# Order of the scan's loads, the last state updates, and half-depth weight units in the out products

**Profile.** One profiled execution on the slowest core, in us unless ns is written; L12 is line 12 of the kernel. 1 busy time (PEld: TensorE's weight loads), 2 busy tenths in 40 slices (PEclk: granted clock), 3 DMA queues, 4 the chain that ended last, 5 costly groups with the idle time before them and its releaser, 6 DMA issues. The chain is left out here.

```text
span 3487.2 us, 47687 instructions
## 1 busy us (share of the span) xinstructions
PE 3279.4 (94%) x18360; PEld 2888.6 (83%) x18360; DVE 1958.4 (56%) x3359; ACT 1000.2 (29%) x2033; POOL 533.8 (15%) x548
## 2 busy tenths in 40 slices
PE   7999999988878999999999799999979999999997
PEld 5665665655677999999999688888869999999996
DVE  5995551337766555445544676664456455445546
ACT  2223442335454311211121242222243111211121
POOL 0010100004443201110111003332222101110110
PEclk7999999999988999999999899999989999999998
DMA  6561111124173211111111212222241111111111
GB/s 264 217 268 42 36 51 40 53 73 112 42 238 94 61 43 37 48 42 42 36 48 42 85 33 63 64 65 67 76 133 49 43 43 36 48 42 42 36 49 55
DMA packets 189173, 257.94 MB, mean 74 GB/s; under 512 B 19580, under 2 KB 165220, under 8 KB 183260
## 3 DMA queue, kind: packets, MB, share of 16 engines
q1 hardware_dynamic: 189020, 255.86, 22.3%
HBM read 231.67 MB, written 24.15 MB: 73 GB/s over the span
## 5 line engine op out<-in xcount | busy, mean ns | idle before, releaser
L1863 PE MATMUL PS<-AHL,WH 128*128 128x384 f32 x3072 | 782.7, 335 | 6.0 <-DVE WL L2212 6.0
L1863 PE MATMUL PS<-Y,WH 128*128 128x384 f32 x3072 | 780.2, 334 | 3.1 <-issue 3.1
L2232 DVE SCALAR_TENSOR_TENSOR XT<-PS,MOD,XT 128x384 f32<-128x384 f32 (+2 forms) x1024 | 495.1, 514 | 224.1 <-PE PS L1863 223.5
L1863 PEld LDWEIGHTS PS<-AHL,WH 128*128 128x128 f32 x3072 | 557.3, 189 | 6.6 <-DVE WL L2212 6.6
L1863 PEld LDWEIGHTS PS<-Y,WH 128*128 128x128 f32 x3072 | 554.6, 188 | 4.2 <-issue 3.7
L1863 PE MATMUL PS<-AHL,WL 128*128 128x384 f32 x1536 | 514.6, 335 | 0.0
L1863 PE MATMUL PS<-Y,WL 128*128 128x384 f32 x1536 | 513.1, 334 | 0.0
L2219 DVE TENSOR_TENSOR AHL<-SQ,AHL 128x384 fp32r<-128x384 f32 x192 | 157.2, 819 | 430.7 <-ACT AHL L1968 430.7
L2146 POOL TENSOR_TENSOR SQ<-RT 128x384 f32<-128x384 f32 x192 | 179.8, 937 | 1319.5 <-ACT RT L1963 1300.1
L1957 ACT ACTIVATE WH<-WU 128x1024 fp32r<-128x1024 f32 x128 | 135.5, 1059 | 729.8 <-DMA WU<-in_wff 729.8
L608 PE MATMUL PS<-HT,WR 128*128 128x384 f32 x960 | 322.2, 493 | 14.9 <-PEq L531 10.3
(11 more groups left out here) (359 smaller groups left out, 4426.8 us busy)
## 6 DMA issues: line engine op xcount, KB each, us to landing
WU<-in_wff SPq DMA_DIRECT2D x128, 512.0 KB, 3.6
XT<-in_wmod SPq DMA_DIRECT2D x13, 2048.0 KB, 9.3
F<-in_wmod SPq DMA_DIRECT2D x9, 2048.0 KB, 9.2
OWR<-in_wslots SPq DMA_DIRECT2D x24, 768.0 KB, 5.1
WR<-in_wslots SPq DMA_DIRECT2D x8, 2048.0 KB, 8.6
PW<-in_wslots SPq DMA_DIRECT2D x24, 512.0 KB, 4.4
OWOR<-in_wslots SPq DMA_DIRECT2D x24, 512.0 KB, 4.3
EB<-cum_rows SPq DMA_DIRECT2D x36, 256.0 KB, 4.4
```

Source lines behind the costliest of these rows:

```text
L1863: mm = nc.tensor.matmul(out, wt(w), x, start=(n == 0 and i == 0), stop=(n == len(terms) - 1 and i == 2))
L2232: ins = nc.vector.scalar_tensor_tensor(out=x, in0=PS[:, 3 + j % 4, a - c * TC:e - c * TC], scalar=MOD[:, l, 40 + b, cond:cond + 1], in1=x, ...
```

**Starting point.**

| | before |
|---|---|
| median of 3 runs | 3481.57 us |
| profiled execution, its own time | 3488.92 us |
| its span | 3487.2 us |
| TensorE busy | 3279.4 us, 94% |
| VectorE busy | 1958.4 us, 56% |
| ScalarE busy | 1000.2 us, 29% |
| GpSimd busy | 533.8 us, 15% |
| mean granted TensorE clock | 0.965 |

**Computes.**

```python
def rmsnorm(x, g):
    y = xf * lax.rsqrt(jnp.mean(xf * xf, axis=-1, keepdims=True) + RMS_EPS)
    return (y * g.astype(jnp.float32)).astype(x.dtype)

def step(h, inp):                       # ssd_scan, one chunk
    ...
    y = jnp.einsum('bijgr,bjgrp->bigrp', wts, xc)
    y = y + jnp.einsum('bign,bgrpn->bigrp', Cc, h) * jnp.exp(cum)[..., None]
    w_end = jnp.exp(cum[:, -1:] - cum) * dtc
    h = h * jnp.exp(cum[:, -1])[..., None, None] + jnp.einsum('bjgn,bjgr,bjgrp->bgrpn', Bc, w_end, xc)
    return h, y

# layer 0: mix = concat([attention, rmsnorm(y_ssd * silu(z), norm_g)]) @ w_out_even      (1536 x 1024)
# layer 1: mix = mlstm_out @ w_out_odd                                                  (1024 x 1024)
# each:    x = x + gate * mix;  x = x + gate2 * sqrelu_mlp(modulate(x, norm_ffn, shift2, scale2))
```

**Patch.** In the scan, the first skip load goes ahead of the rows and states, the other two behind the rows of step 2 and 3, each with a semaphore of its own; and the state is no longer updated in the last two steps (`NU = NS - 2`). In the out products two tiles form a pair that is computed from two units, each with half the row blocks of both tiles' weights; a unit has as many bytes as one before. The waits for Y in layer 1 are cut in two by halves. The norm's operations are put at tiles by a table, `norm_at`, its mean and root one tile later, and the square sums behind a whole pair. Two splits of Y in layer 1 are moved.

```diff
@@ -1430,6 +1431,7 @@
         ZROW = at_word("zero_row", 39424, [P, 512], F32R)
         steps = [(0, 0), (1, 0)] + [x for t in range(8) for x in ((0, 1 + t), (1, 8 - t))]
         NS = len(steps)
+        NU = NS - 2
 
         def state(n):
             return (HC if n < 2 else HS)[:, steps[n][0], :]
@@ -1455,16 +1457,22 @@
                         sp.dma_start(EB[r, n % 3, :].rearrange("p (q i) -> p q i", q=KD), src.unsqueeze(0).broadcast_to((64, KD, P)))\
                           .then_inc(inter_spread[n % 3].sem, 16)
 
+                def skip_load(c):
+                    sp.dma_start(YL[c][:, :, :], skip_spill[:, c, :, :]).then_inc(skip_in[c].sem, 16)
+
                 rows_in(0)
                 pairs_in(0)
+                skip_load(0)
+                pairs_in(1)
+                rows_in(1)
                 for d in range(2):
                     sp.dma_start(HS[:, d, :], ssd0[:, d, :]).then_inc(state_in[d].sem, 16)
-                pairs_in(1)
-                rows_in(1)
                 pairs_in(2)
-                for c in range(NC):
-                    sp.dma_start(YL[c][:, :, :], skip_spill[:, c, :, :]).then_inc(skip_in[min(c, 1)].sem, 16)
                 for n in range(3, NS):
+                    if n == 4:
+                        skip_load(2)
+                    if n == 5:
+                        skip_load(1)
                     if n in (4, 5):
                         sp.wait_ge(state_added.sem, state_added.at(2 * (n - 3)))
                         sp.dma_start(o_ssd[:, n - 4, :], HC[:, n - 4, :]).then_inc(state_out.sem, 16)
@@ -1499,10 +1507,10 @@
                 inputs(0)
                 inputs(1)
                 carry(0)
-                for n in range(NS):
-                    if n + 1 < NS:
+                for n in range(NU):
+                    if n + 1 < NU:
                         carry(n + 1)
-                    if n + 2 < NS:
+                    if n + 2 < NU:
                         inputs(n + 2)
 
             @block.tensor
@@ -1630,8 +1638,9 @@
                     dve.wait_ge(inter_ready.sem, inter_ready.at(n + 1))
                     e = EB[:, n % 3, :]
                     nc.vector.tensor_tensor(e, e, PS[:, 4:6, :].rearrange("p b n -> p (b n)"), ALU.mult).then_inc(inter_scaled.sem, 1)
-                    if n in (0, 3):
-                        dve.wait_ge(skip_in[n // 3].sem, skip_in[n // 3].at(16 + 16 * (n // 3)))
+                    if n in (0, 3, 6):
+                        c = {0: 0, 3: 2, 6: 1}[n]
+                        dve.wait_ge(skip_in[c].sem, skip_in[c].at(16))
                     dve.wait_ge(inter_scaled.sem, inter_scaled.at(n + 1))
                     y = y_of_tile(steps[n][1])
                     nc.vector.tensor_tensor(y, y, e.rearrange("p (q i) -> p q i", q=8), ALU.add).then_inc(inter_added.sem, 1)
@@ -1693,24 +1703,29 @@
             return YR[c][:, (KD + k) * TC:(KD + k + 1) * TC]
 
 
-        def out_weights(sp, kk, n):
+        def out_weights(sp, kk, u):
 
             nw = 3 if kk == y_even else 4
-            b, s = n % KD, n % nw
+            pair, half, s = u // 2 % 4, u % 2, u % nw
             if kk == 12:
-                slot = S_OUTE + b // 2 if b < 4 else S_MORE + b // 2 - 2
-                src = wslots[slot, :, 0:3072].rearrange("p (k n) -> p k n", k=kk)[:, :, b % 2 * P:(b % 2 + 1) * P]
+                slot = S_OUTE + pair if pair < 2 else S_MORE + pair - 2
+                src = wslots[slot, :, 1536 * half:1536 * half + 1536]
+                dst = OWR[s][:, :]
             else:
-                src = wslots[S_OUTO + b // 4, :, :].rearrange("p (k n) -> p k n", k=kk)[:, :, b % 4 * P:(b % 4 + 1) * P]
-            if n >= nw:
-                sp.wait_ge(out_done.sem, out_done.at(n - nw + 1))
-            raw = OWR if kk == y_even else OWOR
-            sp.dma_start(raw[s][:, 0:kk * P].rearrange("p (k n) -> p k n", k=kk), src).then_inc(out_raw[s].sem, 16)
+                src = wslots[S_OUTO + pair // 2, :, :].rearrange("p (k n) -> p k n", k=kk)[:, 4 * half:4 * half + 4, pair % 2 * 256:pair % 2 * 256 + 256]
+                dst = OWOR[s][:, :].rearrange("p (k n) -> p k n", k=4)
+            if u >= nw and (u - nw) % 2 == 0:
+                sp.wait_ge(out_used.sem, out_used.at((u - nw) // 2 + 1))
+            elif u >= nw:
+                sp.wait_ge(out_done.sem, out_done.at(u - nw + 1))
+            sp.dma_start(dst, src).then_inc(out_raw[s].sem, 16)
 
 
         def out_and_mlp(l, kk):
 
             NW = NC * KD
+            norm_at = {(1, 4): (0, 2), (1, 5): (2, 4), (1, 6): (4, 6), (1, 7): (6, 8), (2, 0): (8, 11), (2, 1): (11, 14), (2, 2): (14, 16),
+                       (2, 4): (16, 18), (2, 5): (18, 20), (2, 6): (20, 22), (2, 7): (22, 24)}
             nops = [(c, k, a, e, cond) for c in range(NC) for k in range(KD) for a, e, cond, tc in SEGS if tc == c]
             first_op = [min(m for m, o in enumerate(nops) if o[0] == c) for c in range(NC)] + [len(nops)]
             RB = SM[:, 0:T]
@@ -1818,24 +1833,35 @@
 
                 @block.tensor
                 def _(pe):
-                    def out_tile(n):
+                    def out_pair(n):
+
                         c, b = n // KD, n % KD
-                        pe.wait_ge(out_low.sem, out_low.at(n + 1))
-                        if n >= 4:
-                            pe.wait_ge(out_added.sem, out_added.at(n - 3))
-                        for k in range(kk):
-                            if l == 0 and b == 0:
-                                if k < 4:
-                                    pe.wait_ge(attn_low.sem, 4 * c + k + 1)
-                                elif c == 0 and k % 2 == 0:
-                                    pe.wait_ge(mix_low.sem, mix_low.at(k // 2 - 1))
-                                else:
-                                    pe.wait_ge(mix_low_pool.sem, mix_low_pool.at(k // 2 - 1 if c == 0 else 8 * c + k - 7))
-                            high, low = (W[n % NB][:, s, k * P:(k + 1) * P] for s in range(2))
-                            for i, (w, y) in enumerate(((high, y_high(kk, c, k)), (high, y_low(kk, c, k)), (low, y_high(kk, c, k)))):
-                                mm = nc.tensor.matmul(PS[:, 3 + n % 4, 0:TC], w, y, start=(k == 0 and i == 0),
-                                                      stop=(k == kk - 1 and i == 2))
-                        mm.then_inc(out_done.sem, 1)
+                        for half in range(2):
+                            u = n + half
+                            pe.wait_ge(out_low.sem, out_low.at(u + 1))
+                            if l == 1 and b == 0:
+                                pe.wait_ge(mix_low.sem, mix_low.at((5, 7, 9)[c] if half else (1, 5, 7)[c]))
+                                pe.wait_ge(mix_low_pool.sem, mix_low_pool.at((3, 9, 15)[c] if half else (3, 7, 13)[c]))
+                            for e in range(2):
+                                if half == 0 and n + e >= 4:
+                                    pe.wait_ge(out_added.sem, out_added.at(n + e - 3))
+                                for k in range(half * kk // 2, (half + 1) * kk // 2):
+                                    if l == 0 and b == 0 and e == 0:
+                                        if k < 4:
+                                            pe.wait_ge(attn_low.sem, 4 * c + k + 1)
+                                        elif c == 0 and k % 2 == 0:
+                                            pe.wait_ge(mix_low.sem, mix_low.at(k // 2 - 1))
+                                        else:
+                                            pe.wait_ge(mix_low_pool.sem, mix_low_pool.at(k // 2 - 1 if c == 0 else 8 * c + k - 7))
+                                    a = (k - half * kk // 2) * 256 + e * P
+                                    high, low = (W[u % NB][:, s, a:a + P] for s in range(2))
+                                    for i, (w, y) in enumerate(((high, y_high(kk, c, k)), (high, y_low(kk, c, k)), (low, y_high(kk, c, k)))):
+                                        mm = nc.tensor.matmul(PS[:, 3 + (n + e) % 4, 0:TC], w, y, start=(k == 0 and i == 0),
+                                                              stop=(k == kk - 1 and i == 2))
+                                if half == 1:
+                                    mm.then_inc(out_done.sem, 1)
+                                elif e == 1:
+                                    mm.then_inc(out_used.sem, 1)
 
                     def gate_sum(c):
 
@@ -1907,16 +1933,13 @@
                             last_turn(j)
                     if l == 0:
                         gate_sum(0)
-                    for n in range(NW):
+                    for n in range(0, NW, 2):
                         if l == 0 and n in (4, 12):
                             gate_sum(n // 8 + 1)
                         if l == 1 and n in (4, 6, 8):
                             last_turn(n // 2 + 1)
-                        if l == 1 and n % KD == 0:
```

(48 more changed lines are left out.)

**Effect.** Run time went down by 1.2%.

The changed kernel takes 3442.11 us, median of 4 runs (3439.73 to 3445.51); the kernel before took 3483.2 us beside it (median of 4). The ratio is 0.9881, 95% interval 0.9867 to 0.9894: 41 us, 1.2% faster. Of 18 executions of the kernel before that ran beside the experiments one took 7506 us; it is in no ratio.

What follows compares the result with a forecast made beforehand. TensorE, busy 3279 of 3487 us, was taken to set the time, so only its idle time and slow clock could be won. Terms 6 + 1.5 + 12 + 19 = 38.5 us gave 3443 us, range 3428 to 3462.

Steps and rivals of the forecast that it cites:

- 6 us at the scan's head: Scan head: TensorE's 9.89 us wait for step 2's rows, queued behind three skip loads, shrinks; 6 us won net.
- 1 to 3 us given back to rows of later steps: Scan: two skip loads, each with a state store, now precede steps 3 and 4's rows, perhaps costing 1 to 3 us.
- Two state updates, 1.5 us: Scan's last steps: dropping two state updates removes a product pair (1.95 us) and its 0.65 us wait; 1.5 us won.
- Layer 0, 9 us of idle and 3 of clock: Layer 0's out products: later need for Y and the spread norm cut waits; 9 us idle, 3 us slow clock won.
- Layer 1, 16 us of idle and 3 of clock: Layer 1's out products: less norm work on VectorE and later square sums; 16 us idle, 3 us clock won.
- VectorE's in-order adds start each pair late: Out products: adds of two tiles finishing together delay weight split and squares; with late scan rows, near 3495 us; slower 0.03.

**Why the prediction was right, and where its terms were off.**

**The outcome and its main cause.** The kernel is 41 us faster (ratio 0.9881, interval 0.9867 to 0.9894), because TensorE, busy 94% of the span, waits less in the out products of the two layers and runs faster where the waits are gone. These stretches are 34.5 us shorter in the profiled execution, 21.2 in layer 0 and 13.3 in layer 1; the scan's part alone made the kernel 9.1 us faster. The time was forecast at 3443 and measured at 3442.1, but that they agree within 1 us is partly luck: the term for layer 0 was 9 us too small and the one for layer 1 was 6 us too large, and the two profiled executions lie 8 us further apart than the medians.

**What makes up the two stretches.** Layer 0 has two causes of the same size. The first is VectorE's lag. VectorE runs the weight splits, the adds, the next group's splits of Y and the norm in one program order, and before the change the norm's 16 operations stood in the four tiles where the third group's Y was made. With the norm spread alone, on the kernel before, the whole kernel took 3470.1 us (14.6 us less) and layer 0's stretch 9.7 us less; with the norm put back on four tiles in the changed kernel it took 3450.7 us, and layer 0's stretch 9.8 us more. The second is the room that the half-depth units give the later row blocks of Y, the out products' input: with Y asked for where it was before, units unchanged, the kernel took 3450.5 us and layer 0's stretch grew by 9.9 us. The two add up (9.8 + 9.9 of 21.2 us): one makes VectorE's results, weight splits and Y, earlier, the other needs Y later, and neither had used up the waits. The Trainium skill's "Perfetto Trace Analysis", section "Tensor Engine Instruction (MATMUL, LD_WEIGHTS)", says that VectorE, ScalarE and GpSimd are strict FIFO, that is, they take their work only in the order in which it was issued. The traces agree for VectorE: putting the norm back made TensorE wait 3.03 and 3.29 us for weight splits, work that has nothing to do with the norm but stands behind it.

**"6 us at the scan's head", with 1 to 3 us given back to rows of later steps: the mechanism was right, the size small.** The 9.89 us wait for step 2's rows vanished. The give-back for later rows was 1.45 us (1.5 to 2.2 in all six traces with the new order). TensorE also waited 3.85 us for ScalarE and the decay pairs of step 1, which now stand behind the first skip load; but 2.55 us of that wait stood in one of the two traces with the old order too, so it is not shown to be a cost of the change. From the scan's first product to the first product of the chunk sums the changed kernel needs 25.95 us instead of 33.70, and by the start of the third chunk's sums 8.6 us are won. The scan's part alone made the kernel 9.1 us faster (3474.6 us, ratio 0.9974) where 7.5 had been forecast for the head and the two dropped updates.

**"Two state updates, 1.5 us": fits, not isolated.** The last stretch of the scan, between the last two starts of a chunk sum, fell from 19.2 us to 16.9, but it is also 17.6 in one trace with the old scan and 15.4 in three with the new one. The updates were not dropped alone.

**"Layer 0, 9 us of idle and 3 of clock": too small by 9 us.** Idle time fell by 13.7 us and the same products ran 7.1 us faster. Half of the miss is the clock. It was sized from the products right behind one wait, but short waits of 0.2 to 7.8 us stood at eleven places before, and the mean granted clock of the whole stretch rose from 0.92 to 0.98. The two levels are 1.2 and 2.4 GHz. The Trainium skill's "TensorE: Matmul & The Clock Gate", section "What's actually happening", describes it as a gate that is throttled by default and that activity releases; the trace agrees, 48 products taking 8.59 us in a steady run and 10.07 to 11.23 behind waits of 14.40 and 3.83 us.

**"Layer 1, 16 us of idle and 3 of clock": too large by 6 us, and this is the step that failed.** Over the stretch the idle time fell by 12.1 us and the products ran 1.2 us faster. The out products themselves won 22.8 us, more than forecast. What the forecast did not follow was where VectorE's work went: 7 us of it moved from the out products to behind the last of them, so VectorE reached the last adds and squares late, and TensorE waited 7.97 us (0.86 before) for the last square sum behind the MLP's first tile. With the slow clock behind that wait 9.5 us were given back. The wait fell to 1.86 us with the norm on four tiles, it was 3.76 us with the norm spread and nothing else changed, and 3.37 us with only the square sums back in their old places, so it takes the spread norm together with other parts of the change; which they are is open. With the norm on four tiles layer 1's stretch was 2.8 us shorter than in the changed kernel, so in layer 1 the spread gains nothing beside the rest; alone, on the kernel before, it had gained 5.5 us there. The room of the units gained nothing there either (2.7 us shorter without it). What gained there was a part that the forecast did not name, the moved splits of Y, row blocks 6 and 7 ahead of the weight split (4.8 us of the stretch; the kernel took 3448.2 us with them put back), and one that it did name, the later square sums (4.1 us of the stretch; in the whole time, 3445.9 us, it can't be told apart). These parts don't add up to 13.3 us: two cost 8.9 us when put back, two gain 5.5. Several engines are late at the same boundary, and each part taken away shows the next wait. The pairs by themselves were not run, so how much of layer 1's gain is theirs stays open.

**"VectorE's in-order adds start each pair late", the way to a slower kernel: did not come.** In the out products of layer 1 in the changed kernel TensorE's one wait for an add is 0.16 us. It did show up once the norm was back on four tiles, as 2.96 us.

**What to carry to other kernels.**

When an in-order helper engine falls behind at one boundary, there are two cures: take other work out of the stretch ahead of it, and let the consumer begin with what is ready by splitting its input along the contraction. In layer 0 they added up (9.8 and 9.9 us); in layer 1 neither gained beside the rest of the change. Moved work lands somewhere: follow it to the next thing that waits for that engine, here the last square sum, and choose its place per layer. The layer where the spread gained nothing has tiles of 4.3 us (24 products), the other one tiles of 6.4 (36), which leave VectorE more time; that this is the reason was not tested. On one transfer queue, small rows that are needed soon should not stand behind a bulk load (9.89 us of waiting behind three loads of 1.5 MB here, 1.45 us behind one of them later): issue the load when it is next needed.

**What was not expected of the hardware.**

- Removing waits was worth half as much again as the waits in layer 0: 13.7 us of idle time brought 7.1 us of faster products, the granted clock of the stretch going from 0.92 to 0.98.
- The scan's length differs from trace to trace with the same code: 201.8 and 196.3 us with the old scan, the first wait for step 2's rows being 9.89 us in one and 6.86 in the other, and 185.9 to 190.2 us with the new one. The work between layer 0's MLP and layer 1's out products, which no run changes, took 1314.5 to 1320.0 us. A stage difference of under 3 us between two traces was not read as an effect here unless a wait in the timeline showed it.
- The weights of layer 0 now come as whole runs instead of pieces of one tile's width, those of layer 1 in pieces twice as wide, and the transfers' packets fell from 189173 to 143093 for the same 257.94 MB; a layer 0 unit's time to landing went from a median of 5.1 to 4.3 us. Over the third column group alone, where few other loads run, it is 4.9 against 4.3. With Y asked for as before, layer 0's stretch was 206.7 us against 208.4 with the norm's spread alone, so faster loads, pairs and later square sums together are worth some 2 us there.
